# Diff mixers of a six-layer network: the step lists of TensorE, ScalarE and VectorE in another order

## The chip, the core and the metric

The kernel runs on one core of one Trainium2 chip. The metric is the time of one execution in device microseconds. Engines in this text: TensorE (PE in the profile, PEld its weight loads), ScalarE (ACT), VectorE (DVE), GpSimd (POOL) and SyncE (SP), which issues the weight loads.

## What is computed

A sequence of 256 tokens with 1024 features passes four layers (mixer, then a squared-ReLU MLP) and after them two layers of another kind. The mixers of the first four layers are diff, moba, swa and diff. The change concerns the diff mixer, so layers 1 and 4:

```python
qkv = h @ w_in                                  # 1024 x 3072
q, k, v = jnp.split(qkv, [1024, 2048], axis=-1)
q = apply_partial_rope(q.reshape(B, S, 16, 64), cos, sin) * 64 ** -0.5
k = apply_partial_rope(k.reshape(B, S, 16, 64), cos, sin)
...
s = jnp.einsum('bqhcd,bkhd->bhcqk', qi, k)      # 8 head pairs, c = 0, 1
p = jax.nn.softmax(jnp.where(causal, s, -jnp.inf), axis=-1)
p = p[:, :, 0] - lam * p[:, :, 1]
o = jnp.einsum('bhqk,bkhe->bqhe', p, v)
o = rms_norm(o, sub_g) * (1.0 - lambda_init)
return o.reshape(B, S, 1024) @ w_out
```

All of it is float32. A large product is made of three: each operand is cut into a high part and a low part that fit TensorE's faster format, and high by high, high by low and low by high are summed.

## The kernel before

Every engine runs its own program, and semaphores order them. Weights come in blocks of 2 MB: a diff mixer has six in-blocks (512 columns of w_in each) and two out-blocks (512 rows of w_out each); the MLP's blocks follow. SyncE loads a block into one of three slots of `raw`, ScalarE rounds it to the high part `whi` in two halves (L707), and VectorE subtracts to get the low part `wlo` in two halves (L1740). Both engines call a half ("split", 0) or ("split", 1), and take them in the order of the blocks. The split of in-block 1 belongs to the norm ahead of the mixer, so the first two splits in a mixer's list are those of in-block 2. In the first layer the norm's splits follow the weights as they land.

TensorE's program is a list of steps, `diff_tensor_steps`. An in-block is cut into eight eighths of six products with 512 columns each (L1184 to L1186); ("in", b, e) is eighth e of block b, and the out-blocks are cut likewise. Attention steps stand between them:
- ("heads", n): eight transposes (L1440) that turn the queries and keys of head pairs 2n and 2n+1. They wait for rope n on VectorE (L1833 to L1836). Rope 0 needs the results of in-block 0, rope 1 those of blocks 1 and 2, rope 2 those of 3, rope 3 those of 4 and 5.
- ("scores", p): the products of head pair p (L1348) and its mask (L1354). They wait until both parts of the heads have been copied out of their bank.
- ("turn", p): three transposes of the pair's probabilities (L1369), which wait for VectorE's probabilities.
- ("mix", p): six products with the values (L1399), which wait until ScalarE has copied the turned probabilities.
- ("features", q): four transposes of the normed outputs of pairs 2q and 2q+1 (L1282), which wait for ScalarE's `normed_outputs`, called outputs q.

The other engines have lists too (`diff_scalar_steps`, `diff_vector_steps`). On ScalarE ("in_results", b) copies a block's results from their banks to `qkv` (L903), "heads" rounds the heads (L914), "scores" takes the exponentials (L825), "turn" copies the turned probabilities (L921), "outputs" norms (L876 to L889), and "features" rounds the operand of the out-blocks, `ahi` (L748). On VectorE "heads" makes the low parts (L1960), "scores" the maxima and the shift (L1866, L1878), "turn" the probabilities (L1890 to L1897) and "features" the low parts `alo` (L1776); its "in_results" does nothing but count.

The lists are written by hand, and each engine takes its own in order: a step that waits holds up everything behind it on its engine. Banks of the accumulator are shared by the static table `bank_uses`, which the change leaves alone. All head pairs but pair 6 have their scores in pair 0 of banks; pair 6 has them in pair 3, with the odd in-blocks and heads 2 and 3. Out-block 0 writes its first half to pair 2 and its second half, from its fifth eighth on, to pair 3, for which it waits until that is empty. Out-block 0 needs features 0 at its first unit and features 1 at its third (an eighth is two units); out-block 1 needs features 2 at its first and features 3 at its seventh:

```python
if n == 0 and u in (0, 2):
    pe.wait_ge(*uses.emptied[f"features{u // 2}"])
elif n == 1 and u in ENDS_OPEN:      # ENDS_OPEN = (0, 6)
    pe.wait_ge(*uses.emptied[f"features{2 + ENDS_OPEN.index(u)}"])
```

Of the kernel before, what the change touches and what calls it, by code (L numbers as in the profile page):

```python
# [167 lines left out]
def build(nc, a, out):  # L168
    ctx = ExitStack()
    with ctx:  # L170
# [223 lines left out]
        def diff_tensor_steps():  # L394

            def part(what, b, first, last):
                return [(what, b, e) for e in range(first, last)]

            steps = part("in", 0, 0, 8) + part("in", 1, 0, 7) + [("heads", 0)] + part("in", 1, 7, 8)
            steps += part("in", 2, 0, 2) + [("scores", 0)] + part("in", 2, 2, 7) + [("turn", 0)] + part("in", 2, 7, 8)  # L400
            steps += [("scores", 1)] + part("in", 3, 0, 4) + [("heads", 1)] + part("in", 3, 4, 6) + [("turn", 1)]
            steps += part("in", 3, 6, 8) + [("mix", 0)] + part("in", 4, 0, 1) + [("scores", 2)] + part("in", 4, 1, 2)
            steps += [("mix", 1)] + part("in", 4, 2, 3) + [("heads", 2)] + part("in", 4, 3, 4) + [("turn", 2)]
            steps += part("in", 4, 4, 7) + [("scores", 3)] + part("in", 4, 7, 8) + part("in", 5, 0, 3) + [("turn", 3)]
            steps += part("in", 5, 3, 4) + [("scores", 4)] + part("in", 5, 4, 5) + [("features", 0)]
            steps += part("in", 5, 5, 6) + [("mix", 2)] + part("in", 5, 6, 8)
            steps += [("mix", 3), ("heads", 3), ("turn", 4), ("features", 1), ("scores", 5)]
            steps += [("mix", 4), ("scores", 6)] + part("out", 0, 0, 2) + [("turn", 5), ("mix", 5), ("scores", 7)]
            steps += part("out", 0, 2, 4) + [("turn", 6), ("features", 2)] + part("out", 0, 4, 5) + [("mix", 6)]
            steps += part("out", 0, 5, 6) + [("turn", 7)] + part("out", 0, 6, 7) + [("mix", 7)] + part("out", 0, 7, 8)  # L410
            steps += part("out", 1, 0, 2) + [("features", 3)] + part("out", 1, 2, 8)
            return steps

        def diff_scalar_steps():

            steps = [("in_results", 0), ("split", 0), ("split", 1), ("heads", 0), ("split", 0)]
            steps += [("split", 1), ("scores", 0), ("in_results", 1), ("turn", 0), ("in_results", 2)]
            steps += [("split", 0), ("scores", 1), ("split", 1), ("heads", 1), ("split", 0)]
            steps += [("split", 1), ("turn", 1), ("in_results", 3), ("scores", 2), ("outputs", 0)]
            steps += [("turn", 2), ("heads", 2), ("split", 0), ("in_results", 4), ("scores", 3)]  # L420
            steps += [("split", 1), ("turn", 3), ("scores", 4), ("split", 0), ("features", 0)]
            steps += [("in_results", 5), ("outputs", 1), ("heads", 3), ("turn", 4), ("features", 1)]
            steps += [("split", 1), ("scores", 5), ("split", 0), ("turn", 5), ("scores", 6)]
            steps += [("outputs", 2), ("turn", 6), ("scores", 7), ("split", 1), ("turn", 7)]
            steps += [("out_results", 0), ("features", 2), ("outputs", 3), ("features", 3)]
            return steps

        def diff_vector_steps():

            steps = [("in_results", 0), ("in_results", 1), ("in_results", 2), ("in_results", 3), ("in_results", 4)]  # L430
            steps += [("in_results", 5), ("rope", 0), ("split", 0), ("heads", 0), ("split", 1)]
            steps += [("split", 0), ("scores", 0), ("turn", 0), ("split", 1), ("scores", 1)]
            steps += [("rope", 1), ("split", 0), ("out_results", 0), ("turn", 1), ("split", 1)]
            steps += [("heads", 1), ("scores", 2), ("rope", 2), ("turn", 2), ("split", 0)]
            steps += [("split", 1), ("heads", 2), ("scores", 3), ("turn", 3), ("split", 0)]
            steps += [("scores", 4), ("turn", 4), ("split", 1), ("features", 0), ("rope", 3)]
            steps += [("split", 0), ("heads", 3), ("scores", 5), ("features", 1), ("scores", 6)]
            steps += [("turn", 5), ("split", 1), ("scores", 7), ("turn", 6), ("turn", 7)]
            steps += [("split", 0), ("features", 2), ("features", 3), ("split", 1)]
            return steps  # L440

        def moba_tensor_steps():
# [2128 lines left out]
```

## Time and profile before

| | us |
|---|---|
| median of 3 runs (1476.27 to 1478.24) | 1477.14 |
| the profiled execution | 1475.61 |
| its span, first to last instruction | 1473.9 |
| TensorE busy in it | 1425.9 |
| VectorE busy | 986.9 |
| ScalarE busy | 826.0 |
| mean granted TensorE clock, share of full speed | 0.999 |

Times in the rows are microseconds from the span's start. The diff mixer of the first layer covers about 7 to 132 us of the span, that of the fourth about 874 to 990 us. A timeline row says when an instruction, or a run of equal ones, started, how long it took, which line made it, and in brackets how long its engine had been idle before and which engine's instruction ended that. The idle time of an engine that others don't wait for costs nothing.

### The profile page before, as it was taken

The page shows a single profiled execution, that of the slowest core. Times are in us where ns is not written, and L with a number is a line of the kernel's source. Part 1 is how long each engine was busy: PE and PEld are TensorE (multiplying, and loading weights), DVE is VectorE, ACT ScalarE, POOL GpSimd, SP SyncE. Part 2 cuts the span into 40 slices and gives each one's busy share as a digit, 9 for nine tenths or more (in the row PEclk, how much of TensorE's full clock was granted, in tenths as well). Part 3 has the DMA queues.
Part 4 walks back from the last instruction along what each step waited for, and adds up shares of the span by engine and source line. Part 5 has one row for each costly group of instructions (what it writes and reads, how often), then busy time and mean ns, then how long its engine had stood idle before and what let it go on. Part 6 is the DMA issues. An engine that isn't in the chain of part 4 may idle for free.

```text
span 1473.9 us, 19098 instructions
## 1 busy us (share of the span) xinstructions
PE 1425.9 (97%) x7697; PEld 1199.4 (81%) x7697; DVE 986.9 (67%) x1468; ACT 826.0 (56%) x1337; POOL 44.6 (3%) x72
## 2 busy tenths in 40 slices
PE   8999999999999999989999999999999999999988
PEld 6877888888778888867888888778888878888887
DVE  5675666556666655686755657657556589878985
ACT  6775545445744443464543446666435468856883
POOL 3000000000000000000000000000000020102010
PEclk9999999999999999999999999999999999999999
DMA  9433555554435545432545555425545554425430
GB/s 300 172 115 120 209 185 179 208 184 139 147 115 184 213 174 186 170 130 100 184 174 185 215 186 171 144 94 188 204 172 198 201 143 154 172 77 180 153 115 29
DMA packets 119507, 242.12 MB, mean 164 GB/s; under 512 B 3082, under 2 KB 48956, under 8 KB 119420
## 3 DMA queue, kind: packets, MB, share of 16 engines
q1 hardware_dynamic: 117648, 237.25, 45.5%
q0 software_dynamic: 1408, 3.52, 1.0%
q8 instruction: 61, 1.00, 0.3%
q14 instruction: 26, 0.21, 0.0%
q10 hardware_dynamic: 364, 0.13, 0.0%
HBM read 239.84 MB, written 1.05 MB: 163 GB/s over the span
## 4 chain that ended last, share of the span: by engine, by line
PE 86%; ACT 7%; DVE 4%; issue 1%; DMA 1%; ACTq 0%; DVEq 0%
PE pair L1184 18%; PE pair L1186 18%; PE pair L1185 18%; PE pair L1583 16%; PE pair L1585 8%; PE pair L1348 2%; PE pair L1282 2%; PE pair L1369 1%; DVE wlo L1740 1%; ACT whi L707 1%; PE pair L1399 1%; ACT sm L825 1%; PE pair L1354 1%; ACT xparts L748 1%; PE pair L1387 1%
## 5 line engine op out<-in xcount | busy, mean ns | idle before, releaser
L1740 DVE TENSOR_TENSOR wlo<-raw,whi 128x2048 fp32r<-128x2048 f32 (+2 forms) x240 | 504.4, 2131 | 75.6 <-ACT whi L707 74.5
L707 ACT ACTIVATE whi<-raw 128x2048 fp32r<-128x2048 f32 (+2 forms) x238 | 414.6, 1784 | 57.8 <-DMA raw<-in_mlp_w_down 30.6
L1583 PE MATMUL pair<-xparts,whi 128*128 128x512 f32 x1024 | 260.7, 394 | 2.0 <-DVE xparts L1776 1.8
L1184 PE MATMUL pair<-whi,ahi 128*128 128x512 f32 x640 | 253.0, 395 | 1.4 <-DVE alo L1776 1.1
L1185 PE MATMUL pair<-wlo,ahi 128*128 128x512 f32 x640 | 249.7, 390 | 0.0
L1186 PE MATMUL pair<-whi,alo 128*128 128x512 f32 x640 | 249.6, 390 | 0.0
L1184 PE MATMUL pair<-whi,xparts 128*128 128x512 f32 (+2 forms) x624 | 243.2, 390 | 4.1 <-issue 2.2
L1186 PE MATMUL pair<-whi,xparts 128*128 128x512 f32 (+2 forms) x624 | 236.7, 379 | 0.0
L1185 PE MATMUL pair<-wlo,xparts 128*128 128x512 f32 (+2 forms) x624 | 236.3, 379 | 0.0
L1583 PEld LDWEIGHTS pair<-xparts,whi 128*128 128x128 f32 x1024 | 184.3, 189 | 38.5 <-DVE xparts L1776 4.5
L977 ACT ACTIVATE qkv<-pair 128x512 f32<-128x512 f32 x64 | 38.2, 597 | 271.1 <-PE pair L1585 271.1
L2079 DVE TENSOR_TENSOR qkv<-pair,qkv 128x512 f32<-128x512 f32 x64 | 44.2, 691 | 186.8 <-ACT qkv L977 186.6
L1585 PEld LDWEIGHTS pair<-xparts,wlo 128*128 128x128 f32 x1024 | 141.8, 190 | 11.5
L1585 PE MATMUL pair<-xparts,wlo 128*128 128x256 f32 x1024 | 145.3, 282 | 0.0
L1184 PEld LDWEIGHTS pair<-whi,ahi 128*128 128x128 f32 x640 | 120.4, 188 | 26.6 <-issue 2.8
L1186 PEld LDWEIGHTS pair<-whi,alo 128*128 128x128 f32 x640 | 120.2, 188 | 25.5
L1184 PEld LDWEIGHTS pair<-whi,xparts 128*128 128x128 f32 x624 | 118.2, 189 | 26.4 <-issue 3.6
L1185 PEld LDWEIGHTS pair<-wlo,ahi 128*128 128x128 f32 x640 | 120.4, 188 | 22.7
L1186 PEld LDWEIGHTS pair<-whi,xparts 128*128 128x128 f32 x624 | 118.0, 189 | 22.3
L1185 PEld LDWEIGHTS pair<-wlo,xparts 128*128 128x128 f32 x624 | 118.4, 190 | 19.4
L748 ACT ACTIVATE xparts<-pair,colsB 128x256 fp32r<-128x256 f32 x96 | 37.6, 477 | 113.1 <-PE pair L1282 113.0
L1776 DVE SCALAR_TENSOR_TENSOR xparts<-pair,colsB,xparts 128x256 fp32r<-128x256 f32 x96 | 39.8, 478 | 56.6 <-ACT xparts L748 56.6
(253 smaller groups left out, 1408.7 us busy)
## 6 DMA issues: line engine op xcount, KB each, us to landing
raw<-in_mlp_w_up SPq DMA_DIRECT2D x32, 2048.0 KB, 8.8
raw<-in_mlp_w_down SPq DMA_DIRECT2D x32, 2048.0 KB, 7.6
raw<-in_diff_w_in SPq DMA_DIRECT2D x20, 1024.0 KB, 7.2
raw<-in_w_in SPq DMA_DIRECT2D x10, 2048.0 KB, 7.8
raw<-in_moba_w_in SPq DMA_DIRECT2D x12, 1024.0 KB, 6.1
raw<-in_diff_w_out SPq DMA_DIRECT2D x4, 2048.0 KB, 7.7
raw<-in_w_uq SPq DMA_DIRECT2D x4, 1152.0 KB, 5.4
raw<-in_moba_w_out SPq DMA_DIRECT2D x2, 2048.0 KB, 7.7
```

The source lines that it names most:

```text
L707: act.activation(whi[:, s, cols], raw[:, s, cols], ACT.Copy).then_inc(*t["hi_split"].one())
L748: act.activation(x_hi[:, kt, :], pair_tile(p, j), ACT.Copy, scale=g).then_inc(*t["xhi_written"].one())
L977: act.activation(rising(part), pair[part][:, :, SEQ:2 * SEQ], ACT.Copy).then_inc(*t["small_copied"].one())
L1184: pe.matmul(dst, x_hi, w_hi, start=first, stop=False)
L1185: pe.matmul(dst, x_hi, w_lo, start=False, stop=False)
L1186: return pe.matmul(dst, x_lo, w_hi, start=False, stop=last)
L1282: m = pe.transpose(pair_tile(p, j)[:, tt * P:(tt + 1) * P], tile(kt)(tt), ident[:, :])
L1583: pe.matmul(pair[f % 2][:, f // 2, :], w_hi[:, k, f * P:(f + 1) * P], xparts[:, k, :, :].rearrange("p a n -> p (a n)"), start=k == 0, stop ...
L1585: m = pe.matmul(pair[f % 2][:, f // 2, 0:SEQ], w_lo[:, k, f * P:(f + 1) * P], xhi[:, k, :], start=False, stop=k == KT - 1)
L1740: dve.tensor_tensor(wlo[:, s, cols], raw[:, s, cols], whi[:, s, cols].bitcast(FP32), ALU.subtract)\
L1776: m = dve.scalar_tensor_tensor(out=x[1][:, kt, :], in0=pair_tile(p, j), scalar=g, in1=x[0][:, kt, :].bitcast(FP32), op0=ALU.mult, op1=ALU. ...
L2079: dve.tensor_tensor(rising(part), pair[part][:, :, 0:SEQ], rising(part), ALU.add)\
```

## The change

The three step lists of the diff mixer are replaced by others. They have the same steps with the same tiles; no other function is touched. TensorE's list before and after, in short ("in 1: 0-7" is the first seven eighths of in-block 1):

- before: in 0: 0-8, in 1: 0-7, heads 0, in 1: 7-8, in 2: 0-2, scores 0, in 2: 2-7, turn 0, in 2: 7-8, scores 1, ... in 5: 3-4, scores 4, in 5: 4-5, features 0, in 5: 5-6, mix 2, in 5: 6-8, mix 3, heads 3, turn 4, features 1, scores 5, mix 4, scores 6, out 0: 0-2, turn 5, mix 5, scores 7, out 0: 2-4, turn 6, features 2, out 0: 4-5, mix 6, ...
- after: in 0: 0-8, in 1: 0-6, heads 0, in 1: 6-8, scores 0, in 2: 0-7, turn 0, in 2: 7-8, mix 0, scores 1, ... in 4: 6-8, features 0, in 5: 0-3, turn 3, in 5: 3-4, scores 4, in 5: 4-6, mix 2, in 5: 6-8, mix 3, heads 3, turn 4, features 1, scores 5, mix 4, scores 6, out 0: 0-2, turn 5, out 0: 2-3, mix 5, out 0: 3-4, turn 6, scores 7, features 2, out 0: 4-5, mix 6, ...

```diff
@@ diff_tensor_steps
-            steps = part("in", 0, 0, 8) + part("in", 1, 0, 7) + [("heads", 0)] + part("in", 1, 7, 8)
...
+            steps = part("in", 0, 0, 8) + part("in", 1, 0, 6) + [("heads", 0)] + part("in", 1, 6, 8) + [("scores", 0)]
...
@@ diff_scalar_steps
-            steps = [("in_results", 0), ("split", 0), ("split", 1), ("heads", 0), ("split", 0)]
...
+            steps = [("split", 0), ("split", 1), ("in_results", 0), ("heads", 0), ("split", 0)]
...
@@ diff_vector_steps
...
-            steps += [("split", 0), ("heads", 3), ("scores", 5), ("features", 1), ("scores", 6)]
...
+            steps += [("split", 0), ("heads", 3), ("scores", 5), ("scores", 6), ("features", 1)]
```

Three places in the programs as built. The first is ScalarE at the opening of the first layer's mixer, right behind the last parameter (`lams`); L903 copies the results of in-block 0, L707 rounds the weights of in-block 2, L914 the heads. Before:

```order
L1142 ACT_TABLE_LOAD
L1143 ACTIVATE lams<-lams 128x4
L903 ACTIVATE qkv<-pair,rstd 128x512 x2
L707 ACTIVATE whi<-raw 128x2048 x2
L914 ACTIVATE qk_hi<-pair 128x1024
```

After:

```order
L1142 ACT_TABLE_LOAD
L1143 ACTIVATE lams<-lams 128x4
L707 ACTIVATE whi<-raw 128x2048 x2
L903 ACTIVATE qkv<-pair,rstd 128x512 x2
L914 ACTIVATE qk_hi<-pair 128x1024
```

The copy of the results now stands behind the two halves of the weights.

The second place is VectorE in the tail of the mixer, behind rope 3: a half of the low weights (L1740), heads 3 (L1960), then the maxima and shifts of pairs 5 and 6 (L1866, L1878) and the low parts of features 1 (L1776). Before:

```order
L1740 TENSOR_TENSOR wlo<-raw,whi 128x2048
L1960 TENSOR_TENSOR qk_lo<-pair,qk_hi 128x1024
L1866 TENSOR_REDUCE mx<-pair 128x2 x2
L1878 TENSOR_SCALAR negm<-mx 128x4
L1776 SCALAR_TENSOR_TENSOR alo<-pair,subg,ahi 128x256 x2
L1866 TENSOR_REDUCE mx<-pair 128x2 x2
L1878 TENSOR_SCALAR negm<-mx 128x4
```

After:

```order
L1740 TENSOR_TENSOR wlo<-raw,whi 128x2048
L1960 TENSOR_TENSOR qk_lo<-pair,qk_hi 128x1024
L1866 TENSOR_REDUCE mx<-pair 128x2 x2
L1878 TENSOR_SCALAR negm<-mx 128x4
L1866 TENSOR_REDUCE mx<-pair 128x2 x2
L1878 TENSOR_SCALAR negm<-mx 128x4
L1776 SCALAR_TENSOR_TENSOR alo<-pair,subg,ahi 128x256 x2
```

The low parts of features 1 moved behind the maxima and the shift of pair 6.

The third place is TensorE in out-block 0, at turn 5 (L1369) and mix 5 (L1399; its second group is another row of the same line and follows the first). Before:

```order
L1185 MATMUL pair<-wlo,ahi 128x512
L1186 MATMUL pair<-whi,alo 128x512
L1369 MATMUL pair<-ident,sm 128x128 x3
L1399 MATMUL pair<-qkv,pT 128x128 x3
L1348 MATMUL pair<-qk_hi 128x256 x2
```

After:

```order
L1185 MATMUL pair<-wlo,ahi 128x512
L1186 MATMUL pair<-whi,alo 128x512
L1369 MATMUL pair<-ident,sm 128x128 x3
L1184 MATMUL pair<-whi,ahi 128x512
L1185 MATMUL pair<-wlo,ahi 128x512
L1186 MATMUL pair<-whi,alo 128x512
L1184 MATMUL pair<-whi,ahi 128x512
L1185 MATMUL pair<-wlo,ahi 128x512
L1186 MATMUL pair<-whi,alo 128x512
L1399 MATMUL pair<-qkv,pT 128x128 x3
```

An eighth of out-block 0 now lies between turn 5 and mix 5, and scores 7 (L1348) no longer follows mix 5 directly.

## Rows read from the trace of the kernel before

**Rows 1.** The page: the span, and busy time, share and instructions by engine

```profile
span 1473.9 us, 19098 instructions
...
PE 1425.9 (97%) x7697; PEld 1199.4 (81%) x7697; DVE 986.9 (67%) x1468; ACT 826.0 (56%) x1337; POOL 44.6 (3%) x72
```

**Rows 2.** Both mixers' stretches: us, busy (count) of PE PEld DVE ACT POOL, clock, DMA

```profile
7.00:132.00 125.00, 118.75 (x643) 96.82 (x642) 84.70 (x162) 89.26 (x211) 6.70 (x10) 1.00 0.53 178
874.00:990.00 116.00, 111.70 (x624) 91.35 (x623) 73.12 (x128) 77.73 (x192) 0.57 (x1) 1.00 0.43 150
```

**Rows 3.** Timeline of TensorE, tails of both mixers: start, us, what, [idle before]

```profile
95.61 1.09 PE L1440 MATMUL pair<-ident,qkv 128*128 128x128 f32 x8 [1.64 <-DVE qkv L1836]
...
955.93 1.09 PE L1440 MATMUL pair<-ident,qkv 128*128 128x128 f32 x8 [1.64 <-DVE qkv L1836]
...
965.84 0.94 PE L1399 MATMUL pair<-qkv,pT 128*128 128x128 f32 x6 [0.58 <-ACT pT L921]
...
971.59 0.50 PE L1184 MATMUL pair<-whi,ahi 128*128 128x512 f32 x1
...
984.17 0.47 PE L1184 MATMUL pair<-whi,ahi 128*128 128x512 f32 x1 [0.55 <-DVE alo L1776]
```

**Rows 4.** Timeline of TensorE, first layer, around heads 0

```profile
32.60 0.39 PE L1186 MATMUL pair<-whi,xparts 128*128 128x512 f32 x1
32.83 0.39 PE L1184 MATMUL pair<-whi,xparts 128*128 128x512 f32 x1
...
34.20 1.04 PE L1440 MATMUL pair<-ident,qkv 128*128 128x128 f32 x8
```

**Rows 5.** Timeline of ScalarE, first layer, opening of the mixer

```profile
27.85 1.25 ACT L903 ACTIVATE qkv<-pair,rstd 128x512 f32<-128x512 f32 x2
30.81 3.72 ACT L707 ACTIVATE whi<-raw 128x2048 fp32r<-128x2048 f32 x2 [1.71 <-DMA raw<-in_diff_w_in]
```

**Rows 6.** Timeline: rope 0 in both layers on VectorE, and GpSimd beside it

```profile
30.14 1.12 DVE L1835 TENSOR_TENSOR qkv<-rope_tmp 128x128 f32<-128x128 f32 x1
...
30.03 1.09 POOL L2504 TENSOR_SCALAR_AFFINE_SELECT wsg<-wsg 128x1024 f32<-128x1024 f32 x1 [2.24 <-DMA wsg<-in_sg_w]
...
888.33 0.29 DVE L1833 TENSOR_TENSOR rope_tmp<-qkv,cos 128x128 f32<-128x128 f32 x1
...
889.25 0.29 DVE L1835 TENSOR_TENSOR qkv<-rope_tmp 128x128 f32<-128x128 f32 x1
889.46 0.28 DVE L1836 TENSOR_TENSOR qkv<-rope_tmp 128x128 f32<-128x128 f32 x1
```

**Rows 7.** Timeline of ScalarE, fourth layer, opening of the mixer

```profile
885.53 1.24 ACT L903 ACTIVATE qkv<-pair,rstd 128x512 f32<-128x512 f32 x2
...
897.00 1.03 ACT L914 ACTIVATE qk_hi<-pair 128x1024 fp32r<-128x1024 f32 x1 [6.62 <-PE pair L1440]
```

**Rows 8.** Timeline, fourth layer, tail: VectorE, then TensorE, then ScalarE

```profile
961.51 0.87 DVE L1776 SCALAR_TENSOR_TENSOR alo<-pair,subg,ahi 128x256 fp32r<-128x256 f32 x2
962.30 1.01 DVE L1866 TENSOR_REDUCE mx<-pair 128x2 f32<-128x256 f32 x2
963.35 0.17 DVE L1878 TENSOR_SCALAR negm<-mx 128x4 f32<-128x4 f32 x1
...
963.40 0.39 PE L1184 MATMUL pair<-whi,ahi 128*128 128x512 f32 x1
...
967.27 0.30 ACT L876 ACTIVATE qkv<-pair 128x128 f32<-128x128 f32 x1
...
969.58 1.14 ACT L889 ACTIVATE qkv<-pair,rstd 128x128 f32<-128x128 f32 x4
971.04 0.49 ACT L921 ACTIVATE pT<-pair 128x384 f32<-128x384 f32 x1 [0.32 <-PE pair L1369]
```

**Rows 9.** TensorE by stretch: us, busy (instructions), granted clock, DMA share, GB/s

```profile
657.60:660.40 2.80, 0.00 (x0) 1.00 0.00 0
...
662.00:665.30 3.30, 3.30 (x20) 0.50 0.03 5
```

More of the change, by code:

```diff
@@ L397, in part @@
                 return [(what, b, e) for e in range(first, last)]
-            steps = part("in", 0, 0, 8) + part("in", 1, 0, 7) + [("heads", 0)] + part("in", 1, 7, 8)
-            steps += part("in", 2, 0, 2) + [("scores", 0)] + part("in", 2, 2, 7) + [("turn", 0)] + part("in", 2, 7, 8)
-            steps += [("scores", 1)] + part("in", 3, 0, 4) + [("heads", 1)] + part("in", 3, 4, 6) + [("turn", 1)]
-            steps += part("in", 3, 6, 8) + [("mix", 0)] + part("in", 4, 0, 1) + [("scores", 2)] + part("in", 4, 1, 2)
@@ L403, in diff_tensor_steps @@
[L403 to L406, printed above, removed]
-            steps += [("mix", 3), ("heads", 3), ("turn", 4), ("features", 1), ("scores", 5)]
@@ L408, in diff_tensor_steps @@
[L408 to L411, printed above, removed]
+            steps = part("in", 0, 0, 8) + part("in", 1, 0, 6) + [("heads", 0)] + part("in", 1, 6, 8) + [("scores", 0)]
@@ new lines, in diff_tensor_steps @@
+            steps += part("in", 2, 0, 7) + [("turn", 0)] + part("in", 2, 7, 8) + [("mix", 0), ("scores", 1)]
+            steps += part("in", 3, 0, 4) + [("heads", 1)] + part("in", 3, 4, 7) + [("turn", 1)] + part("in", 3, 7, 8)
+            steps += [("scores", 2)] + part("in", 4, 0, 2) + [("mix", 1)] + part("in", 4, 2, 3) + [("turn", 2)]
+            steps += part("in", 4, 3, 4) + [("heads", 2)] + part("in", 4, 4, 6) + [("scores", 3)] + part("in", 4, 6, 8)
+            steps += [("features", 0)] + part("in", 5, 0, 3) + [("turn", 3)] + part("in", 5, 3, 4) + [("scores", 4)]
@@ new lines, in diff_tensor_steps @@
+            steps += part("in", 5, 4, 6) + [("mix", 2)] + part("in", 5, 6, 8)
+            steps += [("mix", 3), ("heads", 3), ("turn", 4), ("features", 1), ("scores", 5)]
+            steps += [("mix", 4), ("scores", 6)] + part("out", 0, 0, 2) + [("turn", 5)] + part("out", 0, 2, 3)
+            steps += [("mix", 5)] + part("out", 0, 3, 4) + [("turn", 6), ("scores", 7), ("features", 2)]
+            steps += part("out", 0, 4, 5) + [("mix", 6)] + part("out", 0, 5, 6) + [("turn", 7)] + part("out", 0, 6, 7)
@@ L412, in diff_tensor_steps @@
+            steps += [("mix", 7)] + part("out", 0, 7, 8) + part("out", 1, 0, 2) + [("features", 3)]
+            steps += part("out", 1, 2, 8)
             return steps
         def diff_scalar_steps():
-            steps = [("in_results", 0), ("split", 0), ("split", 1), ("heads", 0), ("split", 0)]
-            steps += [("split", 1), ("scores", 0), ("in_results", 1), ("turn", 0), ("in_results", 2)]
-            steps += [("split", 0), ("scores", 1), ("split", 1), ("heads", 1), ("split", 0)]
-            steps += [("split", 1), ("turn", 1), ("in_results", 3), ("scores", 2), ("outputs", 0)]
@@ L420, in diff_scalar_steps @@
[L420 to L425, printed above, removed]
+            steps = [("split", 0), ("split", 1), ("in_results", 0), ("heads", 0), ("split", 0)]
@@ new lines, in diff_scalar_steps @@
+            steps += [("split", 1), ("in_results", 1), ("scores", 0), ("turn", 0), ("in_results", 2)]
+            steps += [("scores", 1), ("split", 0), ("heads", 1), ("split", 1), ("split", 0)]
+            steps += [("turn", 1), ("scores", 2), ("in_results", 3), ("turn", 2), ("outputs", 0)]
+            steps += [("heads", 2), ("split", 1), ("scores", 3), ("features", 0), ("in_results", 4)]
+            steps += [("split", 0), ("turn", 3), ("split", 1), ("scores", 4), ("split", 0)]
+            steps += [("in_results", 5), ("out_results", 0), ("outputs", 1), ("heads", 3), ("turn", 4)]
@@ L426, in diff_scalar_steps @@
+            steps += [("split", 1), ("features", 1), ("scores", 5), ("split", 0), ("turn", 5)]
+            steps += [("scores", 6), ("outputs", 2), ("turn", 6), ("scores", 7), ("split", 1)]
+            steps += [("features", 2), ("turn", 7), ("outputs", 3), ("features", 3)]
             return steps
```

14 lines of the change are left out of this document (7 added, 7 removed).

## The prediction

> **What bounds the kernel now.** I read the page first. TensorE is busy for 1425.9 of 1473.9 us [rows 1], so the other engines matter only where TensorE waits for them. The change touches the diff mixer, which runs in the first layer and in the fourth. The busy times of those two stretches [rows 2] say what is left to win there: TensorE is idle for 6.25 of 125 us in the first (part of it before the mixer's first product) and for 4.3 of 116 us in the fourth. That is a ceiling: were every wait of both stretches removed, the gain would be 10.5 us, 0.7%.
>
> The timeline of TensorE then shows where those waits sit [rows 3]. From the first heads to the end of the in-blocks there are none. The largest comes after the last in-block: heads 3 waits 1.64 us for the rope on VectorE, in both layers alike (95.61 and 955.93). Later mix 5 waits 0.58 us for ScalarE's copy of the turned probabilities, and the second out-block 0.55 us for the low parts of features 3. The reader is to see that the long first part of the mixer has no idle time on TensorE, so a reordering there can only cost, and that the tail offers little.
>
> **The change part by part.** No instruction is added or removed, and no tile changes its size. The TensorE work is the same products, transposes and scores with nearly the same number of changes between kinds, so its busy time is priced at nothing. What is left is where each engine's queue makes another wait.
>
> *Opening of the first layer.* ScalarE now splits in-block 2 (two halves) before it copies the results of in-block 0; it was the other way round. Before, TensorE reached heads 0 at 34.20 without waiting; with heads 0 one eighth earlier it would be there at 32.83, where the seventh eighth begins now [rows 4]. Heads 0 needs rope 0 on VectorE, and rope 0 needs the results of in-block 0. In the trace ScalarE copies these at 27.85 and then sits idle for 1.71 us, because the weights of in-block 2 only land at 30.81 [rows 5]. With the new order the copy stands behind that landing and behind both halves: 30.81 + 3.72 (two halves) + 1.25 (copy). Rope 0 follows; in the fourth layer its six operations take 1.42 us, from 888.33 to 889.74. In the first layer one of them took 1.12 instead of 0.29 us, beside a 1.09 us operation of GpSimd on wsg at 30.03 [rows 6]; at 36 us GpSimd has nothing left, so I take 1.42. Sum: 37.2, with hand-overs 37.25. TensorE waits from 32.83 to 37.25: **4.4 us**. Behind heads 0 are queued the last two eighths of in-block 1, scores 0 and all the rest, and since the trace shows no later wait before the tail, nothing gives the time back. The end after is set by ScalarE and the landing, not by TensorE. Bounds: were rope 0 slowed as in the trace, 5.3; were the weights 1.4 us earlier, 3.0.
>
> *Opening of the fourth layer.* The same reordering costs nothing here. The weights of in-block 2 are split without a wait for them, and the copy that began at 885.53 moves behind 3.7 us of splits: it ends at 890.5, and rope 0 at 892.0. ScalarE copied heads 0 at 897.00, the moment their transposes ended [rows 7]; these take 1.04 us [rows 4], so they began at 895.95, and with one eighth (1.37) less ahead of them they begin at 894.6. That leaves 2.5 us of cover; were it gone, every further microsecond of lateness would be paid in full, as in the first layer.
>
> *Middle.* Mix 0, scores 1, turn 1, turn 2, features 0 and their steps on the other engines change places. I followed each wait with the durations of the same steps: turn 0 and turn 1 have over 2 us of cover, heads 2 about 0.6, turn 2 about 0.4 behind scores 2, features 0 over 4. I price them at nothing; bounds 0 and 0.5 us a layer, for the two thin ones. No gain is possible, as there is no wait to remove.
>
> *Tail.* Heads 3, features 1 and scores 5 keep their waits, since their chain (last in-block, copy, rope, outputs 1) is unaltered. Then two things change, told here with the times of the fourth layer [rows 8].
> First, VectorE now does scores 6 before the low parts of features 1. Out-block 0 needs these low parts at its third unit, which TensorE reached at 963.40. Before, they were done at 962.38 (961.51 + 0.87). Now the maxima of scores 6 start when TensorE delivers, 962.2 to 962.3, the shift ends near 963.4, and 0.87 us later it is 964.25. TensorE waits some 0.85 us in the middle of its second eighth.
> Second, mix 5 no longer stands right behind turn 5; an eighth of out-block 0 lies between, so its 0.58 us wait goes. But ScalarE's outputs 2 takes 3.45 us (967.27 to 970.72) and needs mix 5. With the late third unit, turn 5 falls at 965.7, mix 5 at 967.45, outputs 2 runs 968.3 to 971.75; features 2, which needs it, waits until 971.8, and ScalarE's copy for turn 6 (0.49 us, behind outputs 2) ends at 972.1. The fifth eighth of out-block 0 needs that copy too, as turn 6 shares its bank: it starts at 972.15, where it started at 971.59 [rows 3] with the same steps behind it. So the tail is 0.55 us later in each layer, **1.1 us** for both. Turn 7, mix 7, features 3 and the split of out-block 1 have 0.2 us or more of cover. Bounds: -0.4 a layer if the third unit did not wait, +1.2 if a thin cover fails.
>
> *The clock.* The new wait in the first layer is long: 4.3 us without anything on TensorE (the last product before it starts at 32.60 and takes 0.39) [rows 4]. In the trace the granted clock falls once in mid-kernel: after an idle stretch of 2.80 us from 657.6 it is 0.50 (1.2 GHz) from 662.0 to 665.3 [rows 9]. The waits of 1.64 us [rows 3] let it stay at 1.00. The new stretch is longer than the one that was followed by a fall, so I take a fall of the same length: 3.3 us at half pace lose **1.65 us**. Bounds: 0, and 3.3 for two such stretches.
> The Trainium skill, "TensorE: Matmul & The Clock Gate", section "Why this matters for your kernels", warns of idle gaps between bursts of matmuls, since the engine then falls back to half its clock; this speaks against the change, and the one fall in the trace agrees. By that rule the time is 1484.3, without it 1482.7.
>
> *Sum.* 4.4 + 1.1 + 1.65 = 7.15 us, 0.5%. The profiled execution took 1475.6 us (span 1473.9, the rest lies around it), so it would become 1482.8; the median of the runs was 1.5 us above it, so I add the sum to the median: 1477.1 + 7.15 = 1484.3.
>
> **The rivals.**
> The clock stays up: the wait is there but no fall follows, 1477.1 + 5.5 = 1482.7. For it: one fall is all the trace has, in a stretch with several waits close together; against it: the new gap is 1.5 times as long.
> The end on the other side, not slower: the weights of in-block 2 land early in plain runs. The price decides at 26.4 us, 4.4 earlier than in the profile: from there on heads 0 does not wait, and the tail's 1.1 us leaves 1478.2, no change that could be told. If the tail's third unit did not wait either, 1476.3. For it: it is one execution, and the landing stands in a queue with the first loads; against it: the kernel takes the same time with and without the profile within 0.1%, and ScalarE's wait ended by that landing is in the rows.
> More than the sum: rope 0 slow (+0.8), a second half-clock stretch (+1.65), or a thin cover of the middle or the tail gone (+1): 1485.5 to 1487.5.
> A landing only some 2 us earlier, and no fall: 1480.5.
>
> **How the numbers follow.** Forecast (wait, late tail, one fall) 0.50; clock stays up 0.27; more than the sum 0.10; landing partly earlier 0.06; not slower 0.07. Of the last I give 0.05 to within and 0.02 to faster. A difference under 0.2%, 2.95 us, cannot be told from none, so slower begins at 1480.1; of the partly earlier landings half stay below it. Slower 0.90, same 0.08, faster 0.02. The range goes from 1480.4 to 1486.8: it leaves out the not slower case and half of the partly earlier one below, and the upper half of the dear cases above.
>
> **What would show each step right or wrong.** In the changed kernel's trace: ScalarE's first act in the first diff mixer is the split, started by the landing near 30.8, and the copy follows near 34.5; heads 0 on TensorE starts near 37.2 after an idle stretch of over 4 us put down to VectorE's rope; the granted clock shows 0.5 for about 3.3 us behind it. In the fourth layer heads 0 shows no wait, out-block 0 a wait of some 0.8 us for the low parts in its first quarter, mix 5 none, and features 2 one for outputs 2. I am wrong if heads 0 of the first layer starts without waiting, if a wait of the old tail (the 1.64 us above all) is gone, or if TensorE's idle time in the fourth layer's mixer falls below 4 us.

## Result and profile after

The changed kernel took 1484.24 us (median of 4 runs, 1482.85 to 1485.74), the kernel before beside it 1476.70 (4 runs): a ratio of 1.0044, interval 1.0024 to 1.0063. It is slower, by 7.5 us; the forecast was 1484.3. That the two agree to a tenth is luck in part. The profiled execution of the changed kernel was the longest of its four, 1485.74 (span 1484.0), and later comparisons on other chips, below, found the changed kernel 12 us above the kernel before. So the question for the experiments was which part of this is the change and which part is TensorE's clock.

The page of the changed kernel, part 1, answers to [rows 1]. TensorE's busy time is the same within 1.1 us, with as many instructions on it, and the span is 10.1 us longer.

```profile
span 1484.0 us, 19096 instructions
...
PE 1427.0 (96%) x7697; PEld 1198.4 (81%) x7697; DVE 985.9 (66%) x1468; ACT 826.8 (56%) x1337; POOL 44.9 (3%) x72
```

The windows of both mixers answer to [rows 2] (us, then busy of PE, PEld, DVE, ACT, POOL, granted clock, DMA share, GB/s). In the first layer TensorE is now idle for 12.55 us, where it was 6.25; in the fourth for 4.72, where it was 4.30 in a stretch that is 2.3 us shorter.

```profile
7.00:138.50 131.50, 118.95 (x647) 96.52 (x646) 83.09 (x161) 89.96 (x212) 6.75 (x10) 0.99 0.50 171
882.70:1001.00 118.30, 113.58 (x631) 92.21 (x630) 74.38 (x131) 79.00 (x194) 0.57 (x1) 1.00 0.42 147
```

**Opening of the first layer.** TensorE's timeline, against [rows 4]: heads 0 stands behind the sixth eighth, and TensorE waits 4.60 us for it.

```profile
32.94 0.39 PE L1186 MATMUL pair<-whi,xparts 128*128 128x512 f32 x1
37.92 1.97 PE L1440 MATMUL pair<-ident,qkv 128*128 128x128 f32 x8 [4.60 <-DVE qkv L1836]
```

ScalarE's timeline says why, against [rows 5]: the split of in-block 2 is first, it starts when the DMA lands (the mark behind it), and the copy of in-block 0's results stands behind it in the queue. The third row is ScalarE's copy of heads 0, which had to wait for TensorE in its turn.

```profile
31.48 3.71 ACT L707 ACTIVATE whi<-raw 128x2048 fp32r<-128x2048 f32 x2 [2.49 <-DMA raw<-in_diff_w_in]
35.09 1.25 ACT L903 ACTIVATE qkv<-pair,rstd 128x512 f32<-128x512 f32 x2
39.93 1.02 ACT L914 ACTIVATE qk_hi<-pair 128x1024 fp32r<-128x1024 f32 x1 [3.59 <-PE pair L1440]
```

VectorE's rope 0 follows the copy. Its first and last operation frame 1.42 us (36.44 to 37.86), the length it had in the fourth layer [rows 6].

```profile
36.44 0.29 DVE L1833 TENSOR_TENSOR rope_tmp<-qkv,cos 128x128 f32<-128x128 f32 x1 [7.01 <-ACT qkv L903]
...
37.58 0.28 DVE L1836 TENSOR_TENSOR qkv<-rope_tmp 128x128 f32<-128x128 f32 x1
```

The windows around it show TensorE's clock: 1.00 in the wait, 0.51 behind it (1.2 GHz for nearly all of the 3.5 us).

```profile
33.00:37.80 4.80, 0.32 (x2) 0.00 (x0) 1.32 (x6) 3.34 (x4) 0.54 (x1) 1.00 0.94 322
37.80:41.30 3.50, 3.38 (x12) 3.08 (x13) 2.67 (x3) 1.37 (x2) 0.00 (x0) 0.51 0.03 9
```

**Opening of the fourth layer.** Heads 0 begins without a wait. Rope 0 had ended at 900.90, so 2.77 us of cover are left.

```profile
900.62 0.28 DVE L1836 TENSOR_TENSOR qkv<-rope_tmp 128x128 f32<-128x128 f32 x1
...
903.67 1.03 PE L1440 MATMUL pair<-ident,qkv 128*128 128x128 f32 x8
```

**Tail of the fourth layer.** TensorE's timeline, against [rows 3]: heads 3 waits as before; the third unit of out-block 0 (973.40) and features 2 (980.98) wait anew; mix 5 (976.62) no longer waits, and the second out-block waits as it did.

```profile
965.10 1.09 PE L1440 MATMUL pair<-ident,qkv 128*128 128x128 f32 x8 [1.67 <-DVE qkv L1836]
...
973.40 0.50 PE L1184 MATMUL pair<-whi,ahi 128*128 128x512 f32 x1 [0.71 <-DVE alo L1776]
...
976.62 0.83 PE L1399 MATMUL pair<-qkv,pT 128*128 128x128 f32 x6
...
980.98 0.66 PE L1282 MATMUL pair<-ident,qkv 128*128 128x128 f32 x4 [0.39 <-ACT qkv L889]
981.39 0.47 PE L1184 MATMUL pair<-whi,ahi 128*128 128x512 f32 x1
...
994.07 0.47 PE L1184 MATMUL pair<-whi,ahi 128*128 128x512 f32 x1 [0.54 <-DVE alo L1776]
```

VectorE's timeline has the two steps that changed places (against [rows 8]): the maxima of scores 6 first, then the low parts of features 1.

```profile
971.34 1.02 DVE L1866 TENSOR_REDUCE mx<-pair 128x2 f32<-128x256 f32 x2 [0.60 <-PE pair L1354]
...
972.47 0.87 DVE L1776 SCALAR_TENSOR_TENSOR alo<-pair,subg,ahi 128x256 fp32r<-128x256 f32 x2
```

ScalarE's outputs 2 runs from the first of these rows to the end of the second (977.48 to 980.92); features 2 starts 0.06 us later.

```profile
977.48 0.28 ACT L876 ACTIVATE qkv<-pair 128x128 f32<-128x128 f32 x1
...
979.78 1.14 ACT L889 ACTIVATE qkv<-pair,rstd 128x128 f32<-128x128 f32 x4
```

Where the 10.1 us between the two profiled executions lie, by four places on TensorE's timeline:

| stretch | before | after | difference |
|---|---|---|---|
| start of the span to heads 0 of layer 1 | 34.20 | 37.92 | +3.72 |
| heads 0 to the first product of that layer's second block | 97.76 | 101.27 | +3.51 |
| from there to the first transposes of layer 4 | 738.44 | 740.27 | +1.83 |
| layer 4 to the first product of its second block | 121.88 | 122.73 | +0.85 |
| rest | 481.60 | 481.82 | +0.22 |

The second row holds an eighth of in-block 1 that now stands behind heads 0, 1.1 to 1.4 us of products that the first row has lost, beside the tail and the fall of the clock. The third row holds no diff mixer. Both traces have a fall of the clock in it, in the sliding-window mixer: 3.4 us long before, 6.8 after. That is probably most of the 1.83.

### The profile page after: what moved, and what is told of

It is laid out like the page before. It is cut to its first block, busy times and chain, and to the rows that moved or that the text cites. A ratio compares the mean times of both kernels' runs of the same rounds, so it can differ in the third digit from the quotient of the medians.

```text
span 1484.0 us, 19096 instructions
## 1 busy us (share of the span) xinstructions
PE 1427.0 (96%) x7697; PEld 1198.4 (81%) x7697; DVE 985.9 (66%) x1468; ACT 826.8 (56%) x1337; POOL 44.9 (3%) x72
## 4 chain that ended last, share of the span: by engine, by line
PE 83%; ACT 8%; DVE 5%; DMA 3%; issue 1%; SPq 0%; DVEq 0%; ACTq 0%
PE pair L1184 17%; PE pair L1186 17%; PE pair L1185 17%; PE pair L1583 16%; PE pair L1585 8%; PE pair L1348 2%; PE pair L1282 2%; DMA raw<-in_diff_w_in 2%; ACT whi L707 1%; PE pair L1369 1%; DVE wlo L1740 1%; ACT sm L825 1%; PE pair L1399 1%; PE pair L1354 1%; PE pair L1440 1%
## 5 line engine op out<-in xcount | busy, mean ns | idle before, releaser
L1740 DVE TENSOR_TENSOR wlo<-raw,whi 128x2048 fp32r<-128x2048 f32 (+2 forms) x240 | 504.2, 2131 | 76.9 <-ACT whi L707 75.9
L707 ACT ACTIVATE whi<-raw 128x2048 fp32r<-128x2048 f32 (+2 forms) x238 | 414.3, 1783 | 57.7 <-DMA raw<-in_mlp_w_down 31.9
L1776 DVE SCALAR_TENSOR_TENSOR xparts<-pair,colsB,xparts 128x256 fp32r<-128x256 f32 x96 | 39.8, 477 | 58.0 <-ACT xparts L748 58.0
```

The costliest lines, as they stand in the source:

```text
L707: act.activation(whi[:, s, cols], raw[:, s, cols], ACT.Copy).then_inc(*t["hi_split"].one())
L1740: dve.tensor_tensor(wlo[:, s, cols], raw[:, s, cols], whi[:, s, cols].bitcast(FP32), ALU.subtract)\
L1776: m = dve.scalar_tensor_tensor(out=x[1][:, kt, :], in0=pair_tile(p, j), scalar=g, in1=x[0][:, kt, :].bitcast(FP32), op0=ALU.mult, op1=ALU. ...
```

## Experiments

Three things were to be told apart: ScalarE's order at the opening, VectorE's order in the tail, and the clock. Each kernel ran beside the kernel before on the same chip.

**e1, ScalarE's order undone.** The changed kernel with the copy ahead of the splits again, in both layers:

```diff
-            steps = [("split", 0), ("split", 1), ("in_results", 0), ("heads", 0), ("split", 0)]
+            steps = [("in_results", 0), ("split", 0), ("split", 1), ("heads", 0), ("split", 0)]
```

> The changed kernel, but ScalarE copies the results of in-block 0 ahead of the two splits of in-block 2 again, as the kernel before does. My theory (the opening costs some 4.4 us of waiting and 1.65 us of half clock): heads 0 of the first layer starts without the 4.6 us wait, no stretch of half clock follows it, and the time falls by 5.5 to 6 us to about 1478.4. Rival (the time went into the reordered middle, or into a later launch): it stays within 2 us of 1484.2.

Measured: 1480.26 us (12 runs, 1478.50 to 1489.03), ratio 1.0024 (1.0003 to 1.0044). The timeline of TensorE has heads 0 without a wait, and ScalarE copies first; its wait for the landing is still there but holds up nobody.

```profile
32.38 1.03 PE L1440 MATMUL pair<-ident,qkv 128*128 128x128 f32 x8
```

```profile
27.79 1.25 ACT L903 ACTIVATE qkv<-pair,rstd 128x512 f32<-128x512 f32 x2
30.13 3.72 ACT L707 ACTIVATE whi<-raw 128x2048 fp32r<-128x2048 f32 x2 [1.09 <-DMA raw<-in_diff_w_in]
```

So the order of ScalarE's list is the cause at the opening. The median is 1.9 us above what I expected, and the windows of the first layer's tail show something that [rows 3] had not led me to expect: a fall of the clock right behind heads 3, which waited 1.67 us. The fall stands in the first layer alone; in the fourth heads 3 waits as long, and none follows.

```profile
97.00:103.80 6.80, 6.55 (x40) 5.47 (x40) 2.92 (x6) 5.89 (x14) 0.00 (x0) 0.50 0.39 151
103.80:108.00 4.20, 3.68 (x18) 2.73 (x17) 2.83 (x10) 1.59 (x2) 0.00 (x0) 1.00 0.00 0
```

**e2, VectorE's order undone.** The changed kernel with features 1 ahead of scores 6 again:

```diff
-            steps += [("split", 0), ("heads", 3), ("scores", 5), ("scores", 6), ("features", 1)]
+            steps += [("split", 0), ("heads", 3), ("scores", 5), ("features", 1), ("scores", 6)]
```

> The changed kernel, but VectorE makes the low parts of features 1 ahead of the maxima of pair 6 again. My theory: the 0.71 us wait in the second eighth of out-block 0 goes, and since mix 5 no longer waits for turn 5's copy, the tail ends 1.0 us earlier in each layer: 2.0 us less, 1482.2. Rival (outputs 2 on ScalarE sets the tail whatever happens ahead of it): the wait moves to features 2, and the gain is under 0.4 us a layer, 1483.5 or more.

Measured: 1484.88 us (7 runs, 1483.10 to 1489.12), ratio 1.0051 (1.0033 to 1.0069); no gain in the median. In the trace the term is there: layer 4 up to its second block takes 121.81, 0.92 less than in the changed kernel. VectorE's timeline has the low parts first, and TensorE's third unit does not wait; features 2 still does.

```profile
969.67 0.88 DVE L1776 SCALAR_TENSOR_TENSOR alo<-pair,subg,ahi 128x256 fp32r<-128x256 f32 x2
970.47 1.01 DVE L1866 TENSOR_REDUCE mx<-pair 128x2 f32<-128x256 f32 x2
```

```profile
978.98 0.66 PE L1282 MATMUL pair<-ident,qkv 128*128 128x128 f32 x4 [0.37 <-ACT qkv L889]
```

Against the kernel before (121.88) moving mix 5 behind an eighth brings 0.07, though its wait of 0.58 is gone: features 2 waits 0.37 for outputs 2 instead. That the median did not move had to lie elsewhere than in the tail. One such place is in the windows: the fall at heads 0, 3.4 us long in the changed kernel's first trace, is 6.8 us long here and begins in the wait.

```profile
34.90:41.80 6.90, 4.96 (x16) 4.29 (x17) 5.58 (x9) 3.31 (x4) 0.00 (x0) 0.51 0.17 59
```

**e3, both undone.** The changed kernel with both edits above.

> Both of these at once: the copy ahead of the splits, and features 1 ahead of the maxima of pair 6. My theory: the two are apart in time and add up, 1484.2 - 5.8 - 2.0 = 1476.4, level with the kernel before (1476.7) or up to 1 us under it, because mix 5 no longer waits. Rival (the reordered middle costs something of its own): 1478 or more.

Measured: 1477.99 us (12 runs, 1475.36 to 1482.90), against 1477.91 for the kernel before, ratio 1.0004 (0.9990 to 1.0018), no difference. So the two orders hold the loss, and the rest of the new lists is worth nothing that can be measured (the interval leaves room for 1.5 us less or 2.7 more). It isn't free everywhere: heads 0 comes earlier, but with the landing late (31.61) its copy on ScalarE waits behind the split, and scores 0 waits 1.08 us. In e1, with the landing at 30.13, it doesn't wait.

```profile
37.64 0.39 PE L1348 MATMUL pair<-qk_hi 64*128 64x256 f32 x2 [1.08 <-DVE qk_lo L1960]
```

**e4, the clock held up.** The changed kernel with 36 short products (by `keep_busy`, a helper that the kernel has; their result is overwritten) where TensorE waits for rope 0 in the first layer:

```diff
-                        pe.wait_ge(*t["roped"].after())
                         vacant(f"heads{n}")
+                        if n == 0 and fresh:
+                            keep_busy(pair[1][:, 0, :], 36)
+                        pe.wait_ge(*t["roped"].after())
```

> The changed kernel with 36 small products into an unused bank on TensorE while it waits for rope 0 in the first layer; their result is read by nobody. The wait itself stays. My theory of the clock: without a long idle stretch the granted clock stays at 1.00 from 30 to 45 us, and the time falls by the price of the half-clock stretch, 1.65 us, to 1482.6. Rival (the half clock there costs nothing, since other engines set the pace behind heads 0): 1484.2 within 0.4 us, with the clock at 1.00.

Measured: 1489.70 us (11 runs, 1483.22 to 1501.94), ratio 1.0078 (1.0054 to 1.0102), against my expectation by 7 us. In the trace it does what was expected: the products fill the wait, heads 0 is not later, and the windows have 1.00 behind it.

```profile
33.08 4.10 PE L1322 MATMUL pair<-causal,ident_b 128*128 128x256 bf16 x36
...
37.42 1.10 PE L1442 MATMUL pair<-ident,qkv 128*128 128x128 f32 x8 [0.23 <-DVE qkv L1838]
```

```profile
37.40:41.30 3.90, 3.88 (x22) 3.10 (x22) 3.90 (x3) 2.75 (x3) 0.00 (x0) 1.00 0.03 7
```

From heads 0 to the second block takes 99.67 where it was 101.27: this fall costs **1.60 us** (1.65 forecast). But the median of the runs is no shorter. Both that and e2 called for the changed kernel again, beside e4.

**a2 and e4b, the changed kernel and e4 again.**

> The changed kernel once more, unaltered, so that the runs sent with it have it beside them on the same chip. My theory: 1483 to 1486, 7.0 to 8.0 above the kernel before; heads 0 waits 4.4 to 4.7 and the stretch from the first heads to the first block's products is the only place with a fall of the clock that the kernel before has not. Rival (the falls of the clock lie where they like, and the 7.5 us of the first comparison were in part their luck): less than 6 or more than 9 above.

> The changed kernel with 36 short products before the wait of heads 0 in the first layer, as in e4, once more beside the unaltered changed kernel. My theory: no fall of the clock behind heads 0, the stretch from heads 0 to the first block's products 99.7 instead of 101.3, and the time 1.6 below the changed kernel's in the same call, about 1482.6; the 1489.7 of the earlier runs was a disturbance of those runs. Rival (the products cost something that the one trace did not show): again 3 or more above the changed kernel.

Measured, beside 1477.29 for the kernel before: the changed kernel 1489.50 (6 runs, 1480.93 to 1494.57), ratio 1.0075 (1.0049 to 1.0101); e4b 1486.47 (6 runs, 1481.55 to 1491.63), ratio 1.0065 (1.0045 to 1.0085). Both expectations fell: the changed kernel was 12 us slower than the kernel before here, and e4b's gain over it is well inside the scatter of either. The shortest run of a2 is the profiled one, and it shows another source of scatter: the weights of in-block 2 landed at 29.50, so heads 0 waits only 2.71 us, and no fall follows.

```profile
35.95 1.09 PE L1440 MATMUL pair<-ident,qkv 128*128 128x128 f32 x8 [2.71 <-DVE qkv L1836]
```

```profile
29.50 3.72 ACT L707 ACTIVATE whi<-raw 128x2048 fp32r<-128x2048 f32 x2 [2.85 <-DMA raw<-in_diff_w_in]
```

Over all the traces ScalarE's split of in-block 2 starts between 29.50 and 32.16. In the eight traces of kernels that split first (the changed kernel's three, e2, e4, e4b, e5 and e10), heads 0 begins 6.44 to 6.45 us behind that start, whatever the landing was; the prediction's sum (30.81 to 37.25) made it 6.44.

**e5, ScalarE's order alone.** The kernel before with the reverse of e1's edit (the splits ahead of the copy), TensorE's and VectorE's lists as they were. The list serves both layers.

> The kernel before with one thing of the change: in the first layer ScalarE splits in-block 2 ahead of copying in-block 0's results; TensorE's and VectorE's lists stay. My theory (ScalarE's place in line is the cause, the landing of in-block 2 at 30.8 its measure, whatever TensorE's list is): heads 0 now waits about 3.05 behind the seventh eighth of in-block 1 (34.20 to 37.25), and with the fall of the clock behind it, 1.6, the time is 3.0 to 4.7 above the kernel before, 1480 to 1482.5; nothing at the fourth layer. Rival (the wait comes from heads 0 standing one eighth earlier): no wait of over 0.5 and the time of the kernel before.

Measured: 1483.18 us (8 runs, 1479.20 to 1487.19), ratio 1.0042 (1.0028 to 1.0056); the median is 0.7 above the range I gave. Heads 0, behind seven eighths here, waits 1.99 us with a landing at 30.14, and a fall of 3.4 us follows.

```profile
36.59 1.32 PE L1440 MATMUL pair<-ident,qkv 128*128 128x128 f32 x8 [1.99 <-DVE qkv L1836]
```

```profile
30.14 3.72 ACT L707 ACTIVATE whi<-raw 128x2048 fp32r<-128x2048 f32 x2 [2.51 <-DMA raw<-in_diff_w_in]
33.77 1.24 ACT L903 ACTIVATE qkv<-pair,rstd 128x512 f32<-128x512 f32 x2
```

So this one line of ScalarE's list makes the kernel slower by itself, and the rival (that the wait comes from TensorE's list) is out.

**e6, VectorE's order alone.** The kernel before with the reverse of e2's edit (scores 6 ahead of features 1, in both layers).

> The kernel before with one thing of the change: VectorE takes the maxima of the seventh scores before the low parts of features 1, in both layers; TensorE's and ScalarE's lists stay. My theory: the third unit of out-block 0 waits 0.7 to 0.9 for those low parts, and since the copy that ends mix 5's wait follows TensorE, nothing takes it back: the fourth layer's stretch from its start to its first block's products is 122.55 to 122.75 instead of 121.88, the kernel 1.3 to 1.8 longer. Rival (mix 5's wait of 0.58 takes the delay up): 121.9 to 122.2, and the time within 0.6 of the kernel before.

Measured: 1480.49 us (12 runs, 1476.69 to 1488.34), 2.6 above the kernel before beside it (1477.86), ratio 1.0012 (0.9994 to 1.0029). The profiled execution was the longest one, with six falls of the clock between its start and its end, so its stretches can't be compared; its waits can. The third unit waits 0.67 us in layer 1 (0.56 in layer 4), and mix 5's 0.58 stands behind it undiminished:

```profile
106.15 0.50 PE L1184 MATMUL pair<-whi,ahi 128*128 128x512 f32 x1 [0.67 <-DVE alo L1776]
...
108.72 0.94 PE L1399 MATMUL pair<-qkv,pT 128*128 128x128 f32 x6 [0.58 <-ACT pT L921]
```

So mix 5's wait takes nothing back, as expected. The time alone shows nothing: 1.3 to 1.8 us were expected, and the interval reaches from 0.9 us below the kernel before to 4.3 above it.

**e8 and e9, the kernel before kept busy.** In e8, 24 short products stand ahead of TensorE's wait for the fifth pair's probabilities in the sliding-window mixer; e9 has 13 more ahead of heads 3 in both diff mixers:

```diff
                     elif what == "turn":
+                        if n == 4:
+                            keep_busy(pair[2][:, 0, :], 24)
                         pe.wait_ge(*ready(n))
...
+                        vacant(f"heads{n}")
+                        if n == 3 and mixer == "diff":
+                            keep_busy(pair[p][:, 0, :], 13)
                         pe.wait_ge(*t["roped"].after())
-                        vacant(f"heads{n}")
```

In e9, as in e4, the wait for an empty bank, `vacant`, moves ahead of the products.

> The kernel before with 24 short products of TensorE ahead of its wait for the fifth pair's probabilities in the sliding-window mixer, where it idles for 2.84 and the clock then falls for 3.4 to 6.8; nothing else is altered. My theory (the falls come behind idle stretches and cost half their length): no fall there, and 1.7 to 3.4 less time, 1473.5 to 1475.2. Rival (the falls move to the next waits instead): a fall in the same mixer some microseconds later, and the time of the kernel before.

> The kernel before with the 24 short products in the sliding-window mixer, as in e8, and 13 more ahead of the wait of heads 3 in each layer with the difference mixer, where TensorE idles for 1.64. My theory (the fall of 6.8 that e8's trace has at 97.1 comes behind that wait and costs 2.5 where it comes): no fall in the tails of layers 1 and 4, the stretch from heads 0 to the first block's products 97.7 to 97.9, and the time 0.5 to 1.5 below e8's, 1473.2 to 1474.2, with less scatter. Rival (the falls come regardless, or the products delay heads 3): the tails as in e8 and no time below it, or heads 3 later by 0.2 or more in each layer.

Measured: e8 1474.62 us (11 runs, 1473.14 to 1478.76), ratio 0.9986 (0.9978 to 0.9995); e9 1474.69 (12 runs, 1472.95 to 1477.87), ratio 0.9977 (0.9963 to 0.9992). Both beat the kernel before, by 0.1 to 0.2%, and with it the changed one. The windows of e8 have no fall in the sliding-window mixer, but one of 6.8 us in the first layer's tail; e9 has none there either, and its heads 3, behind the products, begins without a wait.

```profile
97.10:103.90 6.80, 6.58 (x39) 5.53 (x40) 3.67 (x8) 5.89 (x14) 0.00 (x0) 0.50 0.41 160
```

```profile
94.28 1.59 PE L1322 MATMUL pair<-causal,ident_b 128*128 128x256 bf16 x13
95.81 1.09 PE L1442 MATMUL pair<-ident,qkv 128*128 128x128 f32 x8
```

```profile
97.00:104.00 7.00, 5.90 (x51) 4.76 (x49) 5.91 (x13) 6.95 (x17) 0.00 (x0) 1.00 0.51 197
...
660.00:665.00 5.00, 4.40 (x44) 3.21 (x42) 4.89 (x12) 2.60 (x7) 0.00 (x0) 1.00 0.01 2
```

From heads 0 to the second block takes 97.81 in e9 and 100.29 in e8: 2.5 us for that fall. The 0.5 to 1.5 us below e8 that I expected of e9 don't show in the medians, which come from two chips; its scatter (4.9 us) is no smaller than e8's (5.6) by an amount that means much.

**e10 and a3, the changed kernel kept busy, and unaltered.** e10 has e4's products and e9's.

> The changed kernel with short products of TensorE ahead of three kinds of wait: 36 before heads 0 of the first layer (as in e4), 13 before heads 3 of both layers with the difference mixer and 24 in the sliding-window mixer (as in e9). What is left between it and e9 is the waits of the change without falls of the clock. My theory (the 7.5 to 12 between changed and unchanged are waits of 5 to 6.3 plus falls that the waits leave room for): 5.0 to 6.5 above e9's 1474.7, so 1479.7 to 1481.2, with a scatter of 3 to 5 from lowest to highest, and a mean granted clock of 0.996 to 0.999 in the runs. Rival (the change costs more outside the waits that were counted): 1483 or more, at a clock that is as high.

> The changed kernel once more, unaltered, beside e10 on the same chip. My theory: 1483 to 1489, 3 to 6 above e10, and run by run the longer ones have the lower granted clock, by about 1 us for each 0.001. Rival (the scatter is in the waits and not in the clock): runs of one clock as far apart as those of different clocks.

Measured, beside 1477.91: e10 1482.49 (12 runs, 1479.23 to 1485.52), ratio 1.0025 (1.0010 to 1.0040); the changed kernel 1490.39 (9 runs, 1483.38 to 1495.61), ratio 1.0060 (1.0037 to 1.0083). The products take 7.9 us off the changed kernel, so more than half of its 12.5 us on this chip was clock. My expectation for a3 (1483 to 1489, 3 to 6 above e10) was too low in both; that the longer runs have the lower clock, by about 1 us for each 0.001, held. Every run of e10 has a mean granted clock of 0.996 to 0.998, as expected. Its median is 7.8 above e9's (on another chip), over the 5.0 to 6.5 I gave; its profiled execution, with one fall ahead of heads 0 and none in the places kept busy, is 6.5 above e9's (spans 1479.0 and 1472.5). Heads 0 begins at 37.58, still bound by the landing:

```profile
32.32 4.10 PE L1322 MATMUL pair<-causal,ident_b 128*128 128x256 bf16 x36
...
37.58 1.09 PE L1444 MATMUL pair<-ident,qkv 128*128 128x128 f32 x8 [1.16 <-DVE qkv L1842]
```

The profile of a3 is its longest run, 1495.61, with a mean clock of 0.985. Its windows show where the time is: falls behind heads 3 of both diff mixers and two in the sliding-window mixer, the places that e9 and e10 keep busy. (Three others are a fall of 6.8 us around heads 0 and two of 3.4 us elsewhere, at 410.9 and 1414.4.)

```profile
103.60:110.40 6.80, 6.35 (x39) 5.37 (x40) 3.11 (x5) 5.89 (x15) 0.00 (x0) 0.50 0.45 173
663.40:670.20 6.80, 6.26 (x38) 4.49 (x40) 3.26 (x11) 2.38 (x7) 0.00 (x0) 0.50 0.00 0
673.60:683.80 10.20, 9.22 (x49) 6.48 (x50) 7.65 (x22) 4.99 (x19) 0.00 (x0) 0.50 0.01 2
...
974.00:980.80 6.80, 6.60 (x39) 5.62 (x40) 2.92 (x6) 5.89 (x14) 0.00 (x0) 0.50 0.44 162
```

**The runs at equal clock.** Each run is listed with its mean granted clock, to three digits. For each kernel I drew a straight line through its runs, time against clock, and read it at 0.996. The lines fall by 0.7 to 1.3 us for each 0.001, and the runs scatter about them by 0.8 to 1.7 us (standard deviation). Kernels that ran twice or more are pooled, with the first four runs of the changed kernel; the clocks of the runs of the kernel before that stood beside those four are not on record.

| kernel | runs | median | at 0.996 | above before |
|---|---|---|---|---|
| before | 91 | 1477.65 | 1477.7 | |
| changed | 19 | 1486.50 | 1483.7 | 6.0 |
| e4, e4b | 17 | 1488.61 | 1483.4 | 5.7 |
| e10 | 12 | 1482.49 | 1483.8 | 6.1 |
| e1 (opening undone) | 12 | 1480.26 | 1479.2 | 1.5 |
| e2 (tail undone) | 7 | 1484.88 | 1482.2 | 4.5 |
| e3 (both undone) | 12 | 1477.99 | 1478.1 | 0.4 |
| e5 (opening alone) | 8 | 1483.18 | 1481.5 | 3.8 |
| e6 (tail alone) | 12 | 1480.49 | 1479.5 | 1.8 |
| e8 (before, kept busy) | 11 | 1474.62 | 1476.4 | -1.3 |
| e9 (before, kept busy) | 12 | 1474.69 | 1476.7 | -1.0 |

Now the parts add up, as far as so few runs can tell: the standard error of the lines at 0.996 is 0.1 us for the kernel before and 0.3 to 0.8 us for the others. The opening is worth 3.8 alone, 4.5 as the changed kernel against e1, and 4.1 as e2 against e3; the tail 1.8 alone, 1.5 against e2, and 1.1 as e1 against e3. Together 6.0. The changed kernel, e4 and e10 agree at equal clock: there the filling products cost nothing and gain nothing but clock. For e8 and e9 that isn't shown. They lie 1 us below the kernel before even so, read at the low end of their clocks, where each has only three runs. The reading is rough in another way, too: it takes all falls for alike, though the falls that traces can price cost 1.60 us for 3.4 us and 2.5 us for 6.8.

## Why the prediction was right, and where it was not

*Opening of the first layer: right in mechanism and size.* ScalarE's first act is the split at the landing (31.48; I had 30.81), the copy follows, rope 0 takes 1.42, and heads 0 waits 4.60 (4.4 forecast). e1 and e5 show that the place in ScalarE's queue does it, and the 6.44 us from the split's start to heads 0 came out in every trace that has this order. That the wait came so close is partly luck: the landing was 0.67 us later than I took, and TensorE arrived 0.49 later (33.32, not 32.83). Other traces of the changed kernel have waits of 2.71 and 4.67. At equal clock the opening costs 3.8 to 4.5. The rival of a landing earlier in plain runs is real: a2's profiled execution has it, 1480.93 with a wait of 2.71 and no fall, and that rival had said 1480.5. The landing is not a constant to be read from one trace.

*Opening of the fourth layer: right.* Heads 0 shows no wait there, with 2.77 us of cover (2.5 forecast).

*Middle: right at nothing*, as far as the runs tell: by e3's 0.4, and by the fourth layer, which takes 85.6 us from its start to heads 3, where it took 85.5.

*Tail: right in mechanism, the term too small.* The third unit waits 0.71 (0.85 forecast; it is the first of the second eighth, not its middle, as I wrote), mix 5's 0.58 is gone, and features 2 waits 0.39 for outputs 2. From heads 3 to the fifth eighth of out-block 0 the changed kernel takes 16.29 us, where it was 15.66: 0.63 more, with 0.56 forecast. But the whole stretch is 0.85 longer, not 0.55: 0.1 is lost ahead of heads 3 and 0.1 between the fifth eighth and the second out-block, in steps that I had priced at nothing. Twice that is 1.7 for the two layers; at equal clock it is 1.1 to 1.8, with 1.1 forecast.

*The clock: the step that failed.* I read from the trace that waits of 1.64 us leave the clock at 1.00, and added one fall of 1.65 behind heads 0. The fall was there in the profiled execution and costs 1.60. But falls are not one per long wait. Around heads 0 itself e5 has one of 3.4 us, e2 and a3 have one of 6.8, and a2 has none. The same wait before heads 3 was followed by no fall in the kernel before and in the changed kernel's first trace, and by 6.8 us of half clock in e1, e6, e8 and a3. How many an execution meets decides more than the term I priced: 15 of the 91 runs of the kernel before have a mean clock under 0.994, but 9 of the 19 of the changed kernel. The waits alone were forecast at 5.5 and are 6.0 at equal clock. What is left for the clock's term, 1.65 in the sum, is 1.5 in the first comparison, whose 7.5 came close to the sum of 7.15, and 6.2 and 6.5 in the second and third, where the changed kernel lost 12.2 and 12.5. Their medians, 1489.5 and 1490.4, lie above the upper end of my range, so the time that was forecast holds for the first comparison by luck. The rival "more than the sum" (0.10) is the nearest to them, but it ended at 1487.5, as it allowed only one more half-clock stretch. The median of all 19 runs, 1486.5, is just inside the range.

The Trainium skill, "TensorE: Matmul & The Clock Gate", section "Why this matters for your kernels", warns of idle gaps between bursts of matmuls. e8, e9 and e10 agree: in their traces no fall shows at a wait that is filled. The traces go further: falls of 6.8 us came behind waits of 1.64 and 1.67 us as well.

*What stays open.* Why the changed kernel meets more falls than the kernel before: its new waits are in the places named, but e4 filled the longest one and its runs still had a clock under 0.994 in 9 of 17. e10, with the waits of heads 3 and of the sliding-window mixer filled too, had none in 12. Those two waits stand in the kernel before as well, so most of the falls lie there. The runs tell one thing more: the low clocks go with ScalarE's order. Of the kernels without products in those two waits, the ones that split first (changed, e2, e4, e4b, e5) have a clock under 0.994 in 26 of 51 runs, the ones that copy first (before, e1, e3, e6) in 23 of 127. How an order at the opening makes falls so much later more frequent isn't shown.

## What to carry over

In a queue that is worked off in order, a step that feeds the busiest engine must not be put behind one that waits for a transfer: one swap on ScalarE cost some 4 us in a layer where the landing was late, and nothing in the layer where it was early (no wait at heads 0 of the fourth layer). Cover read from one trace holds for that trace: the landing moved by 2 us between executions of the same program (29.50 in a2, 31.48 in the first trace). When two kernels differ by a few tenths of a per cent, compare their runs at equal granted clock before explaining the median, and try short filler products in the waits, which here were worth 3 us on the kernel before and 8 on the changed one.

## What the runs showed of the hardware

The granted clock fell to 0.50 (1.2 GHz) behind waits of 1.64 to 1.67 us in some executions and not in others of the same code; a fall lasted 3.4, 6.8 or 10.2 us; one of 3.4 behind heads 0 cost 1.60 us (changed kernel against e4), and one of 6.8 in a tail 2.5 us (e8 against e9). Products that do no work of the kernel, in the time in which TensorE waited anyway, kept the clock at 1.00: e9's whole span has a mean of 0.999 and is 1472.5 us long.
